# Attention heads: squares of the output made once per head for three of four heads

## The diff under test

For heads 0 to 2 the Square per query tile goes away. One ScalarE Square over the whole head (128 x 2048) writes to a new tile of SBUF, and one VectorE sum reduces it to 16 values per row. The Square stands at the end of the ScalarE list of the unit before the norm, the sum at the head of `norm`. Head 3 keeps the Square per tile. The waits on `o_sq` of the first three heads are gone or replaced with waits on `o_used`.

```diff
+        o2 = sb("o_squares", [P, NT, VD])
+        head_sq = sem("head_squared")
+        LAST = (HEADS - 1) * NT
@@ VectorE, mix(u)
                     if u >= SLOTS:
-                        dve.wait_ge(o_sq, u - SLOTS + 1)
+                        dve.wait_ge(o_used, u - SLOTS + 1)
+                    if u >= LAST + SLOTS:
+                        dve.wait_ge(o_sq, u - SLOTS + 1 - LAST)
@@ VectorE, norm(h)
-                    dve.wait_ge(o_sq, NT * (h + 1))
+                    if h == HEADS - 1:
+                        dve.wait_ge(o_sq, NT)
+                    else:
+                        dve.wait_ge(head_sq, 2 * h + 1)
+                        dve.tensor_reduce(oss[:, h % 2], o2[:], AX.X, ALU.add).then_inc(head_sq, 1)
+                        dve.wait_ge(head_sq, 2 * h + 2)
@@ ScalarE, rows_out(u)
-                    if u:
-                        act.wait_ge(o_sq, u)
-                    act.activation(bank[6 + u % 2][:, 0:VD], bank[6 + u % 2][:, 0:VD], ACT.Square, scale=ri[:, u % SLOTS, 0:1], accum_out=oss[:, h % 2, i:i + 1]).then_inc(o_sq, 1)
+                    if u > LAST:
+                        act.wait_ge(o_sq, u - LAST)
+                    if u >= LAST:
+                        act.activation(bank[6 + u % 2][:, 0:VD], bank[6 + u % 2][:, 0:VD], ACT.Square, scale=ri[:, u % SLOTS, 0:1], accum_out=oss[:, h % 2, i:i + 1]).then_inc(o_sq, 1)
+
+                def head_squares(h):
+                    act.wait_ge(o_used, NT * (h + 1))
+                    if h:
+                        act.wait_ge(head_sq, 2 * h)
+                    act.activation(o2[:], o[:, h % 2], ACT.Square).then_inc(head_sq, 1)
@@ ScalarE, the loop
+                    if n + 1 in NORM_AT:
+                        head_squares(NORM_AT.index(n + 1))
                     if n in NORM_AT:
                         root(NORM_AT.index(n))
@@ TensorE, pv(u, c)
                         pe.wait_ge(o_used, u - 1)
-                        pe.wait_ge(o_sq, u - 1)
+                        if u > LAST + 1:
+                            pe.wait_ge(o_sq, u - 1 - LAST)
```

## The program it belongs to

```python
scores = jnp.einsum('bhmqd,bhmkd->bhmqk', q_blk, kt).astype(jnp.float32)
scores = scores + bias[None, :, None]
p = jax.nn.softmax(scores, axis=-1)
a = p[:, :, 0] - lam * p[:, :, 1]
return jnp.einsum('bhqk,bhkv->bhqv', a.astype(vt.dtype), vt)
...
o = rmsnorm(o, subln_gain) * (1.0 - lambda_init)   # per head: mean of o*o over 128 columns
```

## The kernel as it stood

| | us |
|---|---|
| median of 3 runs (2392.29 to 2399.78) | 2393.55 |
| the profiled execution's own time | 2386.33 |
| its span | 2384.7 |
| attention's stretch of the span, about | 708 to 1125 |
| busy in it: PE, DVE, ACT | 355.7, 308.4, 296.6 |
| ScalarE Square per tile (L1159) x64, median of one | 0.333 |
| its read of the accumulator x64, median of one | 0.201 |

### Its profile

How to read it: one execution, slowest core, us unless ns; L and a number is a source line. 1 busy time by engine, 2 the same in 40 slices (tenths; PEclk the granted TensorE clock), 3 DMA queues, 4 the chain that set the end, 5 groups by cost and what they waited for, 6 DMA issues and landing times. The chain is left out here.

```text
span 2384.7 us, 32604 instructions
## 1 busy us (share of the span) xinstructions
PE 2074.4 (87%) x10318; PEld 1702.6 (71%) x10319; DVE 1410.3 (59%) x2646; ACT 1073.1 (45%) x1581; POOL 516.3 (22%) x631
## 2 busy tenths in 40 slices
PE   4989799858868898986999759999999999999980
PEld 3877677658447786876888637888888888888860
DVE  2789745445228686775534477567558857354544
ACT  3322211122317777776222226566547846354443
POOL 2001000024000000000000014545454645344430
PEclk9999899979969999998999859999999999999995
DMA  7565765462137314301433449779769979666737
GB/s 217 166 229 199 261 220 198 162 220 92 52 91 168 89 36 115 71 1 53 145 129 133 154 142 369 251 257 338 277 223 345 396 276 337 197 233 204 264 79 299
DMA packets 169819, 458.40 MB, mean 192 GB/s; under 512 B 20400, under 2 KB 69632, under 8 KB 143872
## 3 DMA queue, kind: packets, MB, share of 16 engines
q1 hardware_dynamic: 122608, 284.90, 34.7%
q0 software_dynamic: 30848, 138.24, 18.8%
q10 hardware_dynamic: 16272, 34.09, 4.1%
HBM read 342.08 MB, written 115.10 MB: 192 GB/s over the span
## 5 line engine op out<-in xcount | busy, mean ns | idle before, releaser
L1861 DVE TENSOR_TENSOR w_down_lo<-w_down_raw,w_down_hi 128x2048 fp32r<-128x2048 f32 x64 | 144.2, 2288 | 125.5 <-ACT w_down_hi L1798 125.4
L1093 DVE CUSTOM_DVE_ANT_0 scores<-c_bank,alibi 128x512 f32<-128x512 f32 (+3 forms) x320 | 176.3, 607 | 39.0 <-PE c_bank L1206 39.0
L1232 PE MATMUL c_bank<-v_head,map_T 128*128 128x128 f32 x1088 | 150.7, 284 | 31.9 <-ACT map_T L1148 30.5
L1945 PE MATMUL m_bank<-w_down_hi,hidden_T_hi 128*128 128x512 f32 x392 | 160.0, 408 | 6.8 <-DVE w_down_lo L1861 6.8
L1232 PEld LDWEIGHTS c_bank<-v_head,map_T 128*128 128x128 f32 x1088 | 133.8, 194 | 44.5 <-ACT map_T L1148 43.9
L1861 DVE TENSOR_TENSOR w_gate_lo<-w_gate_raw,w_gate_hi 128x2048 fp32r<-128x2048 f32 x63 | 141.6, 2288 | 33.5 <-ACT w_gate_hi L1798 32.5
L1139 ACT ACTIVATE scores<-scores,neg_max 128x128 f32<-128x128 f32 (+15 forms) x128 | 153.4, 1199 | 17.6 <-DVE neg_max L1097 17.5
L1924 PE MATMUL m_bank<-w_gate_hi,rows_T_hi 128*128 128x512 f32 x392 | 156.0, 398 | 4.0 <-issue 2.6
L1924 PE MATMUL m_bank<-w_up_hi,rows_T_hi 128*128 128x512 f32 x392 | 159.0, 406 | 0.0
L1946 PE MATMUL m_bank<-w_down_lo,hidden_T_hi 128*128 128x512 f32 x392 | 156.3, 399 | 0.0
L1925 PE MATMUL m_bank<-w_gate_lo,rows_T_hi 128*128 128x512 f32 x392 | 155.8, 397 | 0.0
(11 more groups left out here) (411 smaller groups left out, 5181.9 us busy)
## 6 DMA issues: line engine op xcount, KB each, us to landing
w_gate_raw<-in_w_gate_dram SPq DMA_DIRECT2D x64, 1024.0 KB
w_up_raw<-in_w_up_dram SPq DMA_DIRECT2D x64, 1024.0 KB, 8.2
w_down_raw<-in_w_down_dram POOLq DMA_DIRECT2D x64, 1024.0 KB
hT_d<-hT_parts SPq DMA_DIRECT2D x32, 512.0 KB, 5.9
hT_parts<-hT_d SPq DMA_DIRECT2D x32, 512.0 KB, 9.0
u_tok<-in_x_dram SPq DMA_DIRECT2D x16, 512.0 KB
qT_d<-proj_out ACTq DMA_DIRECT2D x32, 256.0 KB, 3.2
kT_d<-proj_out ACTq DMA_DIRECT2D x32, 256.0 KB, 3.2
```

The costliest lines, as they stand in the source:

```text
L1093: dve.tensor_tensor_reduce(S[:, s, m, c * BANK:c * BANK + w], bank[2 * (n % 2) + m][:, 0:w], ramp[:, x0:x0 + w], SLOPES[h], -BIG, ALU.add, ...
L1232: last = pe.matmul(bank[6 + u % 2][:, 0:VD], aT[:, n % 2, b * P:(b + 1) * P], v[:, h % 2, kt], start=kt == 0, stop=kt == u % NT)
L1861: dve.tensor_tensor(wlo[w][:, halves[i]], raw[w][:, halves[i]], whi[w][:, halves[i]], ALU.subtract).then_inc(lo_done[w], 1)
L1945: pe.matmul(DN[h][:], hh[:, k], whi[2][:, part(k)], start=k == 0, stop=False)
```

## Measured

Change in run time: +0.38%.

| | before | after |
|---|---|---|
| median of 22 runs each, us | 2393.05 (2388.31 to 2400.67) | 2403.59 (2394.63 to 2408.21) |
| ratio after / before, 95% interval | | 1.0038 [1.0027, 1.0048] |
| the profiled execution's own time, us | 2386.33 | 2405.59 |
| its span, us | 2384.7 | 2404.0 |
| first output copy of the attention, us | 719.38 | 731.28 |

A forecast was written before the change was run, and what follows sets the result against it. No single engine was taken to set the attention's pace, TensorE being nearest (busy 40.4 of 45 us). From 2393.55 us, 3 us back and 6 us of added Square and sum gave 2396.5 us, range 2389 to 2403 us.

The forecast's parts named there:

- ScalarE's freed time is absorbed: Attention tiles: nearly all 16 us of removed per-tile Squares (48 x 0.33 us) should reappear as longer ScalarE waits for the transposes.
- the strongest way to the other side: Loop exponential, mixing, transposes, evacuation: 0.33 us on the path every second tile, 8 us back against 4 us cost, 2389.5 us.
- One us back for each head, at the turn from a wide to a narrow tile: Where TensorE waits for the evacuation, mostly from a 2048-wide tile to a narrow one: 1 us saved a head, 3 us for three.
- The sum costs 1.1 us a head, beside the table load: At the norm: VectorE sum of about 2.2 us runs beside the 1.28 us table load, leaving about 1.1 us on the path.
- Half of the head's Square, 1 us, lies on the path: Ahead of the norm: ScalarE Square of at most 2.2 us delays the exponential the mixing waits for; half counted, 1 us.
- the three sizes: Per head in attention: 1 us back at the turn, about 1.1 us for the sum, 1 us for the head's Square.

## Afterwards

### Why the prediction was right in direction and low in size, and what made the kernel slower

The kernel became slower by 9.1 us (6.5 to 11.5), from a median of 2393.05 to one of 2403.59 us. The forecast was 2396.5 us, 3 us slower, with a range of 2389 to 2403 us. The measured median lies 0.6 us above that range; the ratio 1.0038, taken from the 2393.55 us that the forecast started from, gives 2402.6 us, just inside it. The direction was the forecast one. But the likeliest outcome was said to be a difference within 0.3%, with a chance of 0.69, and it was 0.38% [0.27%, 0.48%], for which the chance given was 0.18.

**The main cause.** At the end of each of three heads, one Square of 2048 elements on ScalarE and one sum of 2048 on VectorE were put where the next tiles are narrow and TensorE already waits for ScalarE. With both added to the kernel of before, and its per-tile Squares kept, the attention took 388.0 instead of 378.0 us up to its 62nd unit and the kernel became 0.47% slower [0.25%, 0.68%]; with the Square alone added it was 384.5 us and 0.39% [0.23%, 0.54%]. In the changed kernel itself the stretch is 385.4 us, 7.4 us longer. Clock aside, the waits of TensorE give: Square 1.14 + 1.14 + 1.49 us, sum 3 x 1.26 us, together 7.6 us; less 3 x 0.7 us won at the turns from a wide to a narrow tile, 5.5 us. The other 1.9 us are 0.6 us at unit 2, ahead of all that the change adds and as large in a second trace of the unchanged kernel, and 0.9 and 0.4 us of products at the half clock behind the first two norms.

**ScalarE's freed time is absorbed: right.** It was said that 16 us less of per-tile Squares would come back as longer waits for the transposes. Over one head that wait rose from 13.4 to 16.8 us, TensorE's busy time in the same 45 us stayed at 40.4 us, and with the Squares gone and nothing in their place the attention took 3.1 us less than in the first trace of before, not 16; the three turns are 2.0 us of that. The case that was put as the strongest way to the other side, in which every second tile wins 0.33 us, is excluded by the same run, since between the turns and the norms it kept no gain. (That case set 8 us against a cost of 4 us, where the forecast itself counted 6; with 6 it would have stood at 2391.5 us.)

**One us back for each head, at the turn from a wide to a narrow tile: right place, too large.** It is 0.7 us, twice the 0.34 us of a Square, at each of three turns: 2.1 us in place of 3.

**The sum costs 1.1 us a head, beside the table load: right.** The estimate of 2.2 us for its duration was 2.28 us in the trace, and TensorE's wait grew by 1.26 us, 3.8 us for three in place of 3.3. The Trainium skill, "VectorE: DVE Perf Modes", section "The perf-mode tier table (the rule you actually need)", puts `tensor_reduce` in the 1x mode, as it does `tensor_tensor` in fp32; the trace agrees, 2.28 against 2.29 us for 2048 elements.

**Half of the head's Square, 1 us, lies on the path: too small.** It lasts 1.91 us and holds the next exponential back by 1.8 us. Added to the old kernel it cost 1.50 us at every norm; in the changed one 1.14, 1.14 and 1.49 us, 3.8 us in place of 3. At the first two norms the missing per-tile Square gives 0.34 us back; in the third the per-tile Square of the last head still stands in front of it. Counting half was a guess where the trace of before had an answer, in a line that the prediction did not look at: TensorE's wait there was 0.58 us before, so it had no slack to give, and only ScalarE's own short waits, 0.3 us, could hide some.

**Nothing was counted for the clock: the term that was left out.** The longer waits were priced as idle time only. Behind a wait of 4.54 us eight products took 2.08 us at the granted clock 0.50, instead of 1.16 us at 1.00. But a second trace of the unchanged kernel shows 2.07 us there too, behind 3.28 us. Over three norms in each of three traces (the unchanged kernel twice, and once with the new tile reserved and unused) they took 1.16 to 2.08 us, 1.5 us in the mean; in the changed kernel and the two with work added they took 2.07 or 2.08 us nine times in nine. So the change makes this more certain rather than new; 1.3 us of the attention's 7.4 belong to it in these two traces, 1.6 us against the mean.

Against the forecast's 3 us, the attention lost 4.4 us more: 2.2 us by the three sizes, 1.3 us by the clock, 0.6 us at unit 2, and 0.3 us of small steps. None of the three sizes was far off, but all erred to the same side, and the clock was counted at nothing.

**What stays open.** The attention's 7.4 us are inside the interval of 6.5 to 11.5 us, and so are the 6.4 and 10.0 us of the two additions inside theirs. These same three traces differ among themselves by 2.7 us in the attention (377.0 to 379.7 us), so a single trace gives these figures to no better than that. All three medians lie 3 to 4 us above what the attention explains. It is not behind the attention: from the last output copy to the end all seven traces take 1271.7 to 1274.2 us. It is ahead of it: the three traces with added work start the attention at 729.5 to 732.9 us, the other four at 719.4 to 726.0 us. In the changed kernel 7 of the 11.9 us are a longer wait of TensorE for the load of one tile (14.3 instead of 7.3 us), but that wait is as long, 13.0 and 14.0 us, in the traces with the tile unused and with the Squares gone. The tile and semaphore alone do not slow the kernel: reserved and unused they gave 0.9996 [0.9981, 1.0010]. No instruction ahead of the attention differs; whether this part is chance or has a cause was not settled.

### What to carry to other kernels

Gathering small operations of an engine that waits in every tile into one large one takes its time from where it was free and puts it where the engine's order makes others wait: 16 us of ScalarE work out, 5.7 us in, and the kernel 9 us slower, 7 to 8 us of it in the stage that was changed. Price the large operation by the next instruction behind it in its engine's list and by the slack of the engine that consumes that, here none, since it waited 0.58 us already, so 1.14 to 1.50 us of the 1.91 counted. And compare stages by a ruler of their own, since two single traces of whole kernels differed by 19 us where the medians differed by 10.5.

### What the runs showed of the hardware

The duration of the same eight products of 128 x 128 behind the same 3.28 us wait was 1.16 us in one trace of the unchanged kernel and 2.07 us in another; the granted clock there was 1.00 and 0.50. The second, between 829.2 and 831.3 us:

```profile
829.20:831.30 2.10, 2.08 (x10) 2.08 (x11) 2.03 (x11) 0.78 (x2) 0.00 (x0) 0.50 0.00 0
```

A table load took 1.283 us each time, and the square root behind it began 0.02 us after it ended (819.70 + 1.28 to 821.00). The Trainium skill, "ScalarE: Activation LUTs", section "What ACT_TABLE_LOAD costs", gives the same 1283 ns for the load and another 1380 ns for a drain; the load agrees, and the drain does not show in this timeline, so a switch costs 1.3 us here.
